# Seven projection units, the halo and the band's norms moved between stages, and the last stage reordered

### What is the reference?

```python
h = _rms_norm(x, norm_g[layer]) * (1.0 + scale[:, None, :]) + shift[:, None, :]
proj = h @ w_in[layer]
(qa, ka, va, fa, za, qb, kb, vb, zb, ga, gb) = jnp.split(proj, offsets, axis=-1)
...
ya = _fox_attention(qa, ka, va, log_f).reshape(B, S, FOX_WIDTH)   # 8 heads x 64, causal
ya = (ya * jax.nn.silu(za)) @ w_o_fox[layer]
...
yb = _swa_attention(qb, kb, vb, swa_sinks[layer])                 # 8 heads, 2 kv heads, window 128
yb = (yb * jax.nn.silu(zb)) @ w_o_swa[layer]
merged = jax.nn.sigmoid(ga) * ya + jax.nn.sigmoid(gb) * yb
x = x + gate[:, None, :] * (merged @ w_out[layer])
```

### Which lines change?

Units 0 to 6 of the tail (queries, keys/values and z) leave it. Their matmuls go into the 8 heads of the forgetting attention as four pieces of 12 matmuls per head; head 4 takes two pieces for the halo's keys and values. Each result is copied to a slot in memory, and the norms of the band's queries and keys are made there, in heads 2 to 5, with Ln and Exp in place of Sqrt and reciprocal and one correction step. The two output banks of the heads become one, the other takes the pieces. The halo's norm is made in heads 2 and 3. The tail keeps 16 units: the merge gates, then both branches' output projections one branch after the other (each as two units of 512 columns and half the rows), then w_out; the sum for the residual's gate (g_sum) moves from the output projections to the first eight units; a scaling of the band's weights goes from GpSimd to ScalarE. In the last key blocks before the heads, a few steps change order, and a Sqrt and an Exp on dummy values are issued early.

```diff
-TAIL_UNITS = [C_QB, C_ZA, C_QB + UNIT, C_ZA + UNIT, C_KB, C_ZB, C_ZB + UNIT] + [C_GA + UNIT * n for n in range(2 * D // UNIT)]
+HEAD_UNITS = [C_ZA, C_QB, C_QB + UNIT, C_KB, C_ZA + UNIT, C_ZB, C_ZB + UNIT]
+GATE_UNITS = [C_GA + UNIT * n for n in range(2 * D // UNIT)]
...
+        nc.scalar.activation(asked[:, 0:1], eps[:], ACT.Sqrt)
...
-        norm(NB - 2)
-        before_last_norm()
+        norm(NB - 2, lambda: queries_out(1), gate_high)
         keys_raw(NB - 1)
-        keys_out(NB - 2)
-        norm(NB - 1)
+        norm(NB - 1, lambda: keys_out(NB - 2), lambda: nc.scalar.activation(asked[:, 1:2], eps[:], ACT.Exp))
         keys_out(NB - 1)
         nc.scalar.activation(keep["Ka"][0][0:HD, ORDER[NB - 1] * P:(ORDER[NB - 1] + 1) * P], ps_t[0][0:HD, 0:P], ACT.Copy).then_inc(keep["last_copied"], 1)
...
-    ps_o = [b[:, 0:P] for b in bank[0:2]]
+    ps_o, ps_u = bank[0][:, 0:P], bank[1]
...
+    BY_CHANNEL, HALO = (0, 5, 6, 7), 4
+    LOAD = [0, 1, 2, 3, 3, 4, 5, 6]
+    LAST_USE = [0, 1, 2, 4, 5, 6, 7]
+    PREPARE = {0: 1, 1: 2, 2: 3, 4: 4, 5: 5, 6: 6}
...
+        sp.dma_start(Ka[1][HD + 2:ROWS, :].bitcast(F32), Ka[0][HD + 2:ROWS, :].bitcast(F32)).then_inc(ka_in[1], 16)
+        keys(1)
+        unit(1)
+        for h in range(2, FOX_H):
+            sp.wait_ge(scored, PER_HEAD * (h - 1))
+            keys(h)
+            if h == 3:
+                sp.dma_start(x_halo, io["x_halo"]).then_inc(halo_in, 16)
+            n = {2: 2, 3: 3, 5: 4, 6: 5, 7: 6}.get(h)
+            if n is not None:
+                sp.wait_ge(unit_mm, LAST_USE[n - 2] + 1)
+                unit(n)
         sp.wait_ge(scored, PER_HEAD * FOX_H)
-        for n in range(1, NRAW):
+        sp.wait_ge(unit_mm, LAST_USE[5] + 1)
+        for n in range(NRAW):
             raw(n)
...
+        def piece(h, part):
+
+            n, c, ks = LOAD[h], part // 2, range(4 * (part % 2), 4 * (part % 2) + 4)
+            if part == 0:
+                if h:
+                    pe.wait_ge(unit_out_done, h)
+                else:
+                    pe.wait_ge(keep["kraw_done"], NB)
+                if h == 2:
+                    pe.wait_ge(halo_step, 3)
+                elif h == HALO:
+                    pe.wait_ge(halo_step, 9)
+            if c == 0:
+                pe.wait_ge(unit_lo_done, 2 * n + part + 1)
+            out = ps_u[:, c * 2 * P:(c + 1) * 2 * P]
+            pair = out.rearrange("p (a t) -> p a t", t=P)
+            for k in ks:
+                first, last = k == 0, k == KT - 1
+                if h in BY_CHANNEL:
+                    nc.tensor.matmul(out, hi_of(n, k, c), keep["hH"][:, :, k, :], start=first, stop=False)
+                    nc.tensor.matmul(out, hi_of(n, k, c), keep["hL"][:, :, k, :], start=False, stop=False)
+                    mm = nc.tensor.matmul(out, U_lo[n % 2][:, k, c, :], keep["hH"][:, :, k, :], start=False, stop=last)
+                else:
+                    hi, lo = (halo_hi[:, k, :], halo_lo[:, k, :]) if h == HALO else (keep["hH"][:, c, k, :], keep["hL"][:, c, k, :])
+                    nc.tensor.matmul(pair, hi, hi_pair(n, k), start=first, stop=False)
+                    nc.tensor.matmul(out, hi, U_lo[n % 2][:, k].rearrange("p c t -> p (c t)"), start=False, stop=False)
+                    mm = nc.tensor.matmul(pair, lo, hi_pair(n, k), start=False, stop=last)
+            if part == (1 if h == HALO else 3):
+                mm.then_inc(unit_mm, 1)
...
-                more = h + 1 < FOX_H
+                more, more_pieces = h + 1 < FOX_H, h != HALO
+                if h == 2:
+                    pe.wait_ge(halo_step, 1)
+                    pe.wait_ge(made, 2)
+                    pe.wait_ge(unit_out_done, h)
+                    nc.tensor.matmul(ps_u[:, 0:P], ones[:], squares[:, 0, :], start=True, stop=True).then_inc(halo_step, 1)
                 turn(h, LOW, 0)
                 turn(h, LOW, 1)
+                piece(h, 0)
                 weigh(h, LOW, 0)
+                weigh(h, LOW, 1)
                 if more:
                     keys_ready(h + 1)
                     score(h + 1, LOW, 0)
                     score(h + 1, LOW, 1)
-                weigh(h, LOW, 1)
                 turn(h, HIGH, 0)
                 turn(h, HIGH, 1)
+                piece(h, 1)
                 weigh(h, HIGH, 0)
                 if more:
                     score(h + 1, HIGH, 0)
                     score(h + 1, HIGH, 1)
                 turn(h, HIGH, 2)
                 weigh(h, HIGH, 1)
+                if more_pieces:
+                    piece(h, 2)
                 turn(h, HIGH, 3)
                 weigh(h, HIGH, 2)
                 if more:
                     score(h + 1, HIGH, 2)
                     score(h + 1, HIGH, 3)
+                if more_pieces:
+                    piece(h, 3)
                 weigh(h, HIGH, 3)
 
         return first_scores, heads
...
             for h in range(FOX_H):
                 more = h + 1 < FOX_H
+                if h:
+                    copy_low_part(out_no(h - 1, HIGH))
+                    unit_out(h - 1)
+                if h == 2:
+                    act.wait_ge(halo_step, 3)
+                    nc.scalar.activation(rms[:], halo_ms, ACT.Ln).then_inc(halo_step, 1)
+                    act.wait_ge(halo_step, 4)
+                    nc.scalar.activation(rms[:], rms[:], ACT.Exp, scale=-0.5).then_inc(halo_step, 1)
                 high(h, LOW, 0)
                 high(h, LOW, 1)
                 for j in range(BANKS[HIGH]):
                     exponential(h, HIGH, j)
-                    if j == 0 and h:
-                        copy_low_part(out_no(h - 1, HIGH))
+                copy_low_part(out_no(h, LOW))
                 high(h, HIGH, 0)
-                copy_low_part(out_no(h, LOW))
+                high(h, HIGH, 1)
                 if more:
                     exponential(h + 1, LOW, 0)
-                high(h, HIGH, 1)
-                if more:
                     exponential(h + 1, LOW, 1)
+                if h in PREPARE:
+                    split_half(PREPARE[h], 0)
+                elif not more:
+                    unit_hi(0)
                 high(h, HIGH, 2)
                 if more:
                     values_hi(h + 1)
-                else:
-                    unit_hi(0)
+                if h in NORMS:
+                    norm_square(NORMS[h])
                 high(h, HIGH, 3)
+                if h in PREPARE:
+                    split_half(PREPARE[h], 1)
+                if h == 3:
+                    act.wait_ge(halo_step, 7)
+                    nc.scalar.activation(halo_hi, x_halo, ACT.Copy).then_inc(halo_step, 1)
+                if h in NORMS:
+                    norm_inverse(NORMS[h])
             copy_low_part(out_no(FOX_H - 1, HIGH))
+            unit_out(FOX_H - 1)
             unit_hi(1)
 
         return prepare, heads
...
-    U_QUERIES, U_KV, U_Z = (0, 2), 4, (1, 3, 5, 6)
-    U_G = 7
-    U_O = U_G + 2 * D // UNIT
-    U_OUT = U_O + D // UNIT
+    U_O = 2 * D // UNIT
...
+    SLOT_QUERIES, SLOT_KV, SLOT_HALO, SLOT_Z = (1, 2), 3, 4, (0, 5, 6, 7)
+    AT_TURN_Q, AT_TURN_K, AT_TURN_HALO, AT_SCORE, AT_WEIGH = (0, 1), 2, 3, 3, 6
...
-            for b in range(2):
-                pool.wait_ge(sums_done, b + 1)
-                pool.tensor_tensor(sc[b][:], sc[b][:], sums[:, b, :].unsqueeze(2).to_broadcast([P, SWA_H, T]), ALU.mult).then_inc(p_scaled, 1)
...
+            def scaled(b):
+                act.wait_ge(sums_done, b + 1)
+                for h in range(SWA_H):
+                    p = nc.scalar.activation(sc[b][:, h, :], sc[b][:, h, :], ACT.Copy, scale=sums[:, b, h:h + 1])
+                p.then_inc(p_scaled, 1)
...
+                if u in (0, 1):
+                    silu(2 * u)
+                    silu(2 * u + 1)
+                if U_O <= u < U_O + 2:
+                    for product in range(2):
+                        n = 2 * (u - U_O) + product
+                        dve.wait_ge(p_done, q + product + 1)
+                        dve.wait_ge(gate_done, n + 1)
+                        nc.vector.tensor_tensor(m_a[:, 2 * n:2 * n + 2, :], ps_p[(q + product) % NPJ][:], gates[:, 2 * n:2 * n + 2, :], ALU.mult
+                                                ).then_inc(p_read[(q + product) % NPJ], 1)
+                elif U_O + 2 <= u < U_OUT:
+                    for product in range(2):
+                        n = 2 * (u - U_O - 2) + product
+                        dve.wait_ge(p_done, q + product + 1)
+                        dve.wait_ge(gate_done, U_O)
+                        dve.wait_ge(late_gates, 1)
+                        if n:
+                            dve.wait_ge(mh_done, n)
+                            dve.wait_ge(ml_done, n)
+                        nc.vector.tensor_tensor(part[:], ps_p[(q + product) % NPJ][:], gates[:, KT + 2 * n:KT + 2 * n + 2, :], ALU.mult
+                                                ).then_inc(p_read[(q + product) % NPJ], 1)
```

(136 more changed lines are left out.)

450 lines of the change are left out of this document (221 added, 229 removed).

### What does the profiler show before the change?

One profiled execution on the slowest core, in us unless ns is written; L12 is line 12 of the kernel. 1 busy time (PEld: TensorE's weight loads), 2 busy tenths in 40 slices (PEclk: granted clock), 3 DMA queues, 4 the chain that ended last, 5 costly groups with the idle time before them and its releaser, 6 DMA issues. The chain is left out here.

```text
span 588.7 us, 9935 instructions; the slowest of 8 cores (581.9 to 588.7 us)
## 1 busy us (share of the span) xinstructions
PE 496.7 (84%) x3401; PEld 453.4 (77%) x3401; DVE 339.5 (58%) x500; ACT 290.2 (49%) x528; POOL 43.4 (7%) x31
## 2 busy tenths in 40 slices
PE   0289989999999998966978888769989996799497
PEld 0278978899999998844867777669989885799486
DVE  3487676566453433345566666554775655658872
ACT  1193325656463554453576766754567267453220
POOL 0000000000000000310111111143000004000000
PEclk9999999999999999985698989979989899799989
DMA  7998411342422221103221110363433124058711
GB/s 215 326 310 276 141 64 39 89 169 76 142 75 71 72 72 37 31 14 91 55 58 46 48 38 2 115 231 142 144 144 144 72 96 162 30 168 297 245 61 55
DMA packets 23854, 68.66 MB, mean 117 GB/s; under 512 B 2074, under 2 KB 11738, under 8 KB 20586
## 3 DMA queue, kind: packets, MB, share of 16 engines
q1 hardware_dynamic: 23804, 68.01, 35.4%
HBM read 62.64 MB, written 1.18 MB: 108 GB/s over the span
## 5 line engine op out<-in xcount | busy, mean ns | idle before, releaser
L1522 DVE TENSOR_TENSOR U_lo<-raw,U_hi 128x2048 fp32r<-128x2048 f32 x22 | 52.6, 2393 | 21.5 <-ACT U_hi L1389 20.2
L301 PE MATMUL bank<-WK_hi,x_hi 128*128 128x512 f32 x128 | 52.7, 412 | 5.7 <-DVE WV_lo L607 5.7
L310 PEld LDWEIGHTS bank<-WV_hi,x_hi 128*128 128x128 f32 x256 | 47.9, 192 | 12.4 <-issue 2.5
L1238 PE MATMUL t_p<-hH,U_hi 128*128 128x256 f32 x192 | 56.8, 296 | 0.0
L1239 PE MATMUL t_p<-hL,U_hi 128*128 128x256 f32 x192 | 55.9, 291 | 0.0
L1240 PE MATMUL t_p<-hH,U_lo 128*128 128x256 f32 x192 | 55.8, 291 | 0.0
L310 PE MATMUL bank<-WV_hi,x_hi 128*128 128x264 f32 (+1 forms) x256 | 52.5, 287 | 2.3 <-ACT V L470 2.3
L310 PE MATMUL bank<-WV_lo,x_hi 128*128 128x264 f32 (+1 forms) x256 | 52.3, 286 | 0.0
L310 PE MATMUL bank<-WV_hi,x_lo 128*128 128x264 f32 (+1 forms) x256 | 52.1, 285 | 0.0
L1027 DVE TENSOR_TENSOR Plo<-bank,Phi 128x512 fp32r<-128x512 f32 x48 | 32.5, 690 | 34.0 <-ACT Phi L948 30.2
L303 PE MATMUL bank<-WK_hi,x_lo 128*128 128x512 f32 x128 | 50.8, 397 | 0.0
(11 more groups left out here) (269 smaller groups left out, 1202.6 us busy)
## 6 DMA issues: line engine op xcount, KB each, us to landing
raw<-in_w_units SPq DMA_DIRECT2D x23, 1024.0 KB, 5.9
w_ada<-in_w_ada SPq DMA_DIRECT2D x16, 512.0 KB, 11.9
x_row<-in_x_rows SPq DMA_DIRECT2D x16, 512.0 KB, 4.2
x_raw<-in_x_blocks SPq DMA_DIRECT2D x14, 512.0 KB, 5.2
w_raw<-in_w_in SPq DMA_DIRECT2D x8, 512.0 KB, 18.7
w_gate<-in_w_ada SPq DMA_DIRECT2D x8, 512.0 KB, 5.4
Ka<-K SPq DMA_DIRECT2D x7, 512.0 KB
Wq_raw<-in_w_units SPq DMA_DIRECT2D x2, 1024.0 KB, 7.4
```

Source lines behind the costliest of these rows:

```text
L301: nc.tensor.matmul(out, hi, WKh[:, k, :], start=k == 0, stop=False)
L310: mm = nc.tensor.matmul(out, x, w[:, k, cols], start=first and k == 0, stop=last and k == KT - 1)
L1238: nc.tensor.matmul(bank, Uh[u % NU][:, k, cols], hi(k), start=k == ks[0], stop=False)
L1522: nc.vector.tensor_tensor(Ul[u % NRAW][:], raw[u % NRAW][:], Uh[u % NU][:].bitcast(F32), ALU.subtract).then_inc(u_lo[0], 1)
```

### What were the times without the change?

| | |
|---|---|
| median of 3 runs | 588.16 us |
| the profiled execution, its span on the slowest core | 590.27 us, 588.7 us |
| TensorE busy | 496.7 us (84%) |
| VectorE, ScalarE busy | 339.5 us (58%), 290.2 us (49%) |
| U_hi of one unit, ScalarE 128x2048 (L1389) | 1904 ns |
| U_lo of one unit, VectorE 128x2048 (L1522) | 2393 ns |
| GpSimd busy | 43.4 us |
| HBM read | 62.64 MB |
| 236 to 396 us: TensorE busy, granted clock | 128.56 of 160.00 us, 0.86 |
| 536 to 549 us: TensorE, VectorE busy | 9.45, 11.62 of 13.00 us |
| 549 to 560 us: TensorE, VectorE busy | 4.68, 8.87 of 11.00 us |

### What was predicted before the run?

The prediction took TensorE to bound both stages, heads and tail. Its terms, -42 + 22 - 7 + 3 - 1 + 1 = -24 us, gave 564 us, with an 80% range of 553 to 578 us.

### Faster or slower?

Run time went down by 2.3%.

The changed kernel takes 574.1 us (median of 4 runs, 573.74 to 574.75) against 588.16 us; the ratio is 0.977, 95% interval 0.9743 to 0.9797. Forecast were 564 us, a range of 553 to 578, and a gain of 24 us; the gain is 14. (In some runs the cores of one die show a lower clock and take longer; such runs are left out of all comparisons here.)

A forecast was written before the change was run, and what follows sets the result against it.

The forecast's parts named there:

- the pieces themselves: Heads: after hiding in idle time, the moved matmuls make the heads grow by about 22 us, to some 15.9 us each.
- Idle time alone: Heads: some 2.15 us a head are idle; eight heads hide about 17 us, short drains perhaps 3 us more.
- ScalarE's and VectorE's added work: Heads: a unit's split adds 1.9 and 2.4 us, copies and norms 1.5 and 2; both stay under 15.9 us.
- the reorder of the last key blocks: Before the heads: the reordered key blocks give about 1 us.
- 42 us of matmuls: Tail: seven units and half a unit for the halo, 360 matmuls, leave it, 42 us.
- 7 us won back from two waits: Tail: g_sum under the gate units and half the merge done early take 7 us off waits for m_lo and merged.
- 3 us lost in the band's chain: Tail: scores, softmax and weighing have five units fewer to hide behind, and scaling falls to ScalarE: 3 us lost.
- 1 us by later loads: Tail: the later first tail loads cost about 1 us.
- The counter-case: Heads grow by 7 us each instead of 2.8, giving 598 us; chance of slower by over 0.3%: 0.07.
- function changes between Exp and Ln: Heads, counter-case: with the output bank and copies ahead of Phi, these delay each head, which grows by 7 us.
- the single output bank: Heads, counter-case: with function changes and copies ahead of Phi, it delays each head, which grows by 7 us.
- The heads as a cycle of engines: Heads, counter-case: bound by a cycle of engines rather than by TensorE; 56 us against 42 + 4 us saved.

### Why was the prediction right in direction and short in the sum?

**What made the kernel faster.** 360 matmuls, 0.117 us each at full clock, left the tail, where TensorE is packed, for the heads, where it had idle time. This is the main cause of the gain. On the mean of the cores the tail shrank by 44.4 us, 45 were forecast. In the heads these matmuls cost only part of their 42 us: with the halo's norm and the band's norms left out, the heads last 129.5 us against 111.2 before, so the pieces themselves, with their splits and copies, cost 18.3 us, where I had 22. Idle time alone, which I had named as the place where they hide, does not explain this: TensorE's idle time fell by 13.2 us, from 20.7 to 7.5, and its busy time grew by 31.4 us and not by 42. A part of these other 10.6 us is the clock, which rose from 0.94 to 0.98 in the heads; I estimate it at some 4 us, as the missing clock share times the length falls from 0.06 x 111.2 us to 0.02 x 129.5 us. The rest is not taken apart.

**Where the expected gain went.** I took ScalarE's and VectorE's added work, copies and norms, as free, because their sums stayed under the head's 15.9 us (8.6 and 8.8 us of a head before, 3.4 and 4.4 us added). This step failed. Leaving out the halo's norm alone brought the ratio to the kernel before from 0.977 to 0.9626, 8.5 us; leaving out the band's norms as well brought it to 0.9465, 9.5 us more. These 18 us of norms are what the sum lacked: the heads grew by 36.4 us, not 22. On the mean of the cores 11.4 of the 18.1 us in the heads are TensorE's idle time (18.9 against 7.5 us), and 6.7 are busy time, with the granted clock at 0.94 against 0.98.

In one head the sum itself was over: in head 2, which has the halo's norm beside a unit's split and a band norm, VectorE worked 17.30 us on the core shown. In the other heads it worked 6.1 to 14.2 us, within the sum, and they still lasted 16.2 to 21.9 us. A sum tells whether an engine has room, not whether the operation that TensorE waits for comes in time. In the traces each engine works in program order, and the norms stand ahead of low halves and bank copies that TensorE waits for: one low half had its input at 323.4 us and ran at 326.49 us, behind the halo's scaling. That this order, more than the amount of work, makes the cost is read from the waits; no run kept all the work and put it behind what TensorE needs.

**How the halo's norm costs.** In the trace of the changed kernel (slowest core) TensorE waits 4.91 us for GpSimd's squares and 4.36 us for a low half of the exponentials (Plo), which stands behind VectorE's scaling of the halo. The 6.2 us behind that wait run at granted clock 0.51, the 1.2 GHz level, with 30 matmuls where 44 had gone into 4.9 us. But removing one of these places does not give its length back. With all of the norm's steps one head later, heads 1 and 2 shrank to 16.2 and 17.8 us, head 3 grew to 26.8, and the ratio was 0.9741, within the noise of 0.977. With only the scaling left out, the kernel took 571.87 us instead of the 567 that the wait and the slow stretch behind it promised. With GpSimd's instruction held back so that it no longer ran beside VectorE's, a step fell from 2.42 to 0.29 us and TensorE's wait from 4.36 to 2.2, and the time stayed at 574.13 us: a wait of 2.6 us for the output bank appeared in the next head, again with the low clock behind it (0.55). In none of these runs did the end come earlier by as much as the waits that were removed.

**The key blocks.** I gave the reorder of the last key blocks 1 us. Putting the old order back in the changed kernel made it slower by 7.2 us (medians, 581.28 us) or 5.2 us (ratios), and the first transposes of the heads come 6.6 us later. The trace of before shows waits there between 225 and 279 us: 2.3 us for the values, which the changed kernel no longer has, and 8.8 us for the last keys' halves, of which 7.2 us remain. The prediction took no number from that stretch. This error of 4 to 6 us has the opposite sign to the one in the heads, and without it the time would have been 578 to 580 us, at or beyond the end of the range. That the time fell inside it is luck.

**The tail.** 45 us were forecast, 44.4 measured, but the parts are others, and their sum fits by luck too. I had 42 us of matmuls, 7 us won back from two waits, 3 us lost in the band's chain and 1 us by later loads. Measured, TensorE's busy time fell by 44.9 us and its idle time did not fall: 25.6 against 25.1 us on the mean of the cores. The wait for the low half of the merged branches is 5.9 us instead of 6.5, that for the merged product 1.4 instead of 3.6, so 2.8 of the 7 us came; the scaling of the band's weights on ScalarE makes a wait of 5.9 us where GpSimd's made 2.7, about the 3 us that I had set. No run shows the 1 us for the loads by itself.

**The counter-case.** I had named function changes between Exp and Ln and the single output bank as the strongest way to a slower kernel. In the changed kernel's heads ScalarE has no table load at all: on the core shown the last one before them starts at 257.69 us and the next at 418.24 us. The Ln of a norm takes 0.29 us and its Exp 0.21. The Trainium skill's page "ScalarE: Activation LUTs", section "Table sets: the hidden batching unit", says that one set holds both exp and ln, so that the pair needs one load; the trace agrees. The output bank costs 2.0 us in three waits. The heads as a cycle of engines were the right fear, by half: they cost 14 us more than forecast instead of 34.

### What carries over to other kernels?

Before work is moved into a stage with idle time, list for each in-order engine what the new operation stands ahead of, and where the bottleneck engine waits for that next; the sum of busy times only says that it could fit. Dense matmuls filled such a stage well here (42 us for 18), dependent chains over three engines did not (18 us for two sets of small norms). And when a wait is found, leave the whole chain out once before mending one place of it: here moving the chain by a head, leaving out its scaling or parting two colliding instructions gave 0 to 3.6 us each, leaving out the whole chain 8.5.

### What did the runs show of the hardware?

GpSimd's tensor_tensor (2.36 us, reads and writes on-chip memory, SBUF) held up VectorE's instruction of two memory inputs until it ended: 2.42 us instead of 0.29 for 128x128, and in another run 3.36 instead of 1.23 us for 128x1024; with GpSimd's start moved behind it, 0.29 us. The step of 2.42 us ended at 324.50, GpSimd's at 324.36. The Trainium skill's page "SBUF — State Buffer", section "SBUF: two separate sides", states it as an exclusive lock on a shared port pair, taken by GpSimd or by a VectorE instruction that is in a two-port mode or has two SBUF inputs, the latter only against a GpSimd one that reads; the traces agree.

A VectorE tensor_scalar of 128x8 with one memory input (half_var) was held up too: 1.08 us in two runs and 1.19 us in a third while GpSimd's instruction ran. In the changed kernel it took 0.17 us in head 2, where GpSimd's did not run, and 1.10 us in head 3, where it did; in heads 4 and 5, on half and a quarter of the elements, 1.54 and 1.73 us, again beside GpSimd. So the band's norms collide in three of their four heads. In the kernel without the scaling (core 7), VectorE and then GpSimd:

```profile
324.60 1.08 DVE L1201 TENSOR_SCALAR half_var<-var 128x8 f32<-128x8 f32 x1
```
```profile
323.27 2.38 POOL L905 TENSOR_TENSOR Vs<-V,Vs 128x1024 fp32r<-128x1024 f32 x1 [12.04 <-ACT Vs L1077]
```

It ended at 325.68, GpSimd's at 325.65. The changed kernel, VectorE in heads 2 and 3, then GpSimd in head 3:

```profile
327.93 0.17 DVE L1201 TENSOR_SCALAR half_var<-var 128x8 f32<-128x8 f32 x1
346.76 1.10 DVE L1201 TENSOR_SCALAR half_var<-var 128x8 f32<-128x8 f32 x1
```
```profile
345.43 2.40 POOL L905 TENSOR_TENSOR Vs<-V,Vs 128x1024 fp32r<-128x1024 f32 x1 [21.07 <-ACT Vs L1077]
```

Two other kinds were not held up. VectorE's low halves from the accumulators (Plo) that started while GpSimd's instruction ran, 36 on the 8 cores of the changed kernel, took 0.69 us in the median, as the 316 apart from it did. Its reductions of 128x256 (var), one memory input, took 0.41 us beside GpSimd and apart from it, 16 of each.
